# A transformer block on one core: the front from host-transposed inputs, with row factors applied behind the products

## The edit

The host hands over x and the memory also transposed (`xT`, `memT`). `hT_hi`/`hT_lo` and `mT_hi`/`mT_lo` are made from these by ScalarE and VectorE, with the gains but without the rows' factors `rstd`. The factors are applied behind the products: for q, k, mk and xq inside their own norms, for v and mv at the eviction, for cu as a squared row broadcast by a TensorE product (`r_rows`), for the gates and the conv branch in the operations that read the products. The forget logits are made from two stacked weight parts in 16 products, transposed first and then given factor and bias. The loads are put in another order: halves of xT and piece 0 in turn, then piece 1, x, piece 2, memT, piece 3; the memory's rows follow piece 5, the gates' biases step 12 instead of step 2.

```diff
-    jobs = [(-1, "hT", g) for g in range(4)]
-    jobs += [(0, "logit_f", 0)]
-    jobs += [(1 + g // 2, "mT", g) for g in range(4)]
+    jobs = [(0, "logit_f", 0)]
...
+    jobs += [(10, "r_rows", 0)]
...
+            xT = xT_d.rearrange("p (k s) -> p k s", k=KD)
+            for h, loaded in ((0, raw_half_loaded), (1, raw_loaded[0])):
+                ks = slice(h * KD // 2, (h + 1) * KD // 2)
+                sp.dma_start(xT_raw[:, ks], xT[:, ks]).then_inc(xT_loaded[h], 16)
+                sp.dma_start(raw[0][:, 2 * h:2 * h + 2], piece_source(0)[:, 2 * h:2 * h + 2]).then_inc(loaded, 16)
+            load_piece(1)
             for t in range(NT):
                 sp.dma_start(x1[:, t], x_d[t * P:(t + 1) * P, :]).then_inc(x_loaded[t], 16)
...
+            load_piece(2)
+            sp.dma_start(memT_raw[:].rearrange("p k s -> p (k s)"), memT_d).then_inc(memT_loaded, 16)
+            load_piece(3)
...
+                if p == 5:
+                    for t in range(NT):
+                        sp.dma_start(mem_tok[:, t], mem_d[t * P:(t + 1) * P, :]).then_inc(mem_loaded[t], 16)
...
+            def hi_of(raw_T, hi, gains, g, done):
+                for k in (2 * g, 2 * g + 1):
+                    ins = nc.scalar.activation(hi[:, k], raw_T[:, k], ACT.Copy, scale=cols[:, gains + k:gains + k + 1])
+                ins.then_inc(done, 1)
...
+            def lo_of(raw_T, hi, lo, gains, g, hi_ready, done):
+                dve.wait_ge(hi_ready, g + 1)
+                for k in (2 * g, 2 * g + 1):
+                    ins = nc.vector.scalar_tensor_tensor(lo[:, k], raw_T[:, k], cols[:, gains + k:gains + k + 1],
+                                                         plain_f32(hi[:, k]), ALU.mult, ALU.subtract)
+                ins.then_inc(done, 1)
...
+                if kind == "cu":
+                    rows = JOB["r_rows", 0]
+                    dve.wait_ge(aux_free[rows % 4], rows // 4 + 1)
+                    block_done(dve, b)
+                    for i in range(2):
+                        ins = nc.vector.tensor_tensor(conv_cu[:, 2 * i:2 * i + 2],
+                                                      banks[i][:].rearrange("p (c s) -> p c s", c=2),
+                                                      r_row_2[:].unsqueeze(1).to_broadcast([P, 2, SEQ]), ALU.mult)
+                    ins.then_inc(block_free[n % 2], 1)
...
-                        nc.vector.tensor_tensor(gate[:, t], banks[t][:], bias_gate[b[1]][:, b[2] * W:(b[2] + 1) * W],
-                                                ALU.add).then_inc(gate_biased, 1)
+                        nc.vector.scalar_tensor_tensor(gate[:, t], banks[t][:], rstd[:, STAT[0] + t:STAT[0] + t + 1],
+                                                       bias_gate[b[1]][:, b[2] * W:(b[2] + 1) * W],
+                                                       ALU.mult, ALU.add).then_inc(gate_biased, 1)
...
+                if step - 1 in MT_STEPS:
+                    for g in range(2):
+                        lo_of(memT_raw, mT_hi, mT_lo, C_GM, 2 * MT_STEPS.index(step - 1) + g, mT_hi_done, mT_lo_done)
...
                     for k in range(KD):
-                        for c, (a, w) in enumerate(((hT_hi, wf_hi), (hT_lo, wf_hi), (hT_hi, wf_lo))):
-                            ins = nc.tensor.matmul(bank[0:FOX_H, 0:SEQ], w[:, k], a[:, k],
-                                                   start=(k == 0 and c == 0), stop=(k == KD - 1 and c == 2))
+                        for c, a in enumerate((hT_hi, hT_lo)):
+                            ins = nc.tensor.matmul(bank[0:2 * FOX_H, 0:SEQ],
+                                                   wf_parts[:, k].rearrange("p a h -> p (a h)"), a[:, k],
+                                                   start=(k == 0 and c == 0), stop=(k == KD - 1 and c == 1))
...
-            for t in range(NT):
-                pe.wait_ge(xs_ready, t + 1)
-                for g in range(4):
-                    for k in (2 * g, 2 * g + 1):
-                        ins = nc.tensor.transpose(aux[g][:, (k % 2) * SEQ + t * P:(k % 2) * SEQ + (t + 1) * P],
-                                                  xs[:, t, k * P:(k + 1) * P], ident[:])
-                    if t == NT - 1:
-                        ins.then_inc(aux_ready, 1)
```

More of the change, by code:

```diff
@@ L47 @@
 C_XQ, C_XK, C_FQ, C_FK, C_BF = 36, 37, 38, 39, 40
-NCOLS = 41
+NCOLS = C_BF + FOX_H
 R_NEG, R_POS, R_END = 64, 96, 104
 STAT = [0, 2, 4, 20, 36, 44, 52, 56]
+RSTD_ORDER = [0, 2, 3, 1, 4, 5]
+MT_STEPS = (1, 3)
 def blocks_and_pieces():
@@ L104 @@
 JOB = {(kind, arg): n for n, (_, kind, arg) in enumerate(JOBS)}
-SPLIT_JOBS = [n for n, (_, kind, _) in enumerate(JOBS) if kind in ("hT", "mT", "fox_y", "mem_y", "zT")]
+SPLIT_JOBS = [n for n, (_, kind, _) in enumerate(JOBS) if kind in ("fox_y", "mem_y", "zT")]
 SPLIT_NO = {n: i for i, n in enumerate(SPLIT_JOBS)}
@@ L142, in jobs_at, with hybrid_block @@
     return [(n, kind, arg) for n, (s, kind, arg) in enumerate(JOBS) if s == step]
-def hybrid_block(nc, x_d, mem_d, w_front, w_up, w_down,
+def hybrid_block(nc, x_d, mem_d, xT_d, memT_d, w_front, w_up, w_down,
                  cols_d, spread_d, wf_d, wr_d, b_gate, b_up, b_down, out):
@@ L161, in hybrid_block @@
         cols = sb("cols", [P, NCOLS], F32)
-        qcols = sb("qcols", [P, 2], F32)
+        qcols = sb("qcols", [P, 8], F32)
         spread = sb("spread", [P, NEXP], F32)
@@ L196, in hybrid_block @@
         tok = sb("tok", [P, 2, NT, W], F32, u)
+        start_mkT = u.at
         xqT = sb("xqT", [P, MEM_H, SEQ], F32, u)
         mkT = sb("mkT", [P, MEM_H, SEQ], F32, u)
+        memT_raw = sb("memT_raw", [P, KD, SEQ], F32, Region(nc, start_mkT, u.at))
         v_tok = sb("v_tok", [P, NT, W], F32, u)
@@ L207, in hybrid_block @@
         conv_u = sb("conv_u", [P, KB, SEQ + 2], F32, v)
+        r_row_2 = sb("r_row_2", [P, SEQ], F32, v)
         r = in_slots(4, 5)
@@ L219, in hybrid_block @@
         yT_lo = [sb("y_fox_lo", [P, KB, SEQ], F32R, last), y_conv_lo, sb("y_mem_lo", [P, KB, SEQ], F32R, r)]
+        mem_tok = sb("mem_tok", [P, NT, D], F32, in_slots(10, 11))
         bias_gate = [sb("bias_gate0", [P, D], F32, last), sb("bias_gate1", [P, D], F32, r),
@@ L239, in hybrid_block @@
         merged = sb("merged", [P, NT, D], F32, second_half[0])
-        xs = merged
+        xT_raw = sb("xT_raw", [P, KD, SEQ], F32, halves_of(6)[1])
         hT_lo = sb("hT_lo", [P, KD, SEQ], F32R, second_half[1])
@@ L248, in hybrid_block @@
         f_cols = sb("f_cols", [P, NT, R_END], F32, y)
-        f_tmp = sb("f_tmp", [FOX_H, 3, SEQ], F32, y)
+        f_part = sb("f_part", [2 * FOX_H, SEQ], F32, y)
+        f_tmp = sb("f_tmp", [P, 2, NT, FOX_H], F32, y)
         wf = sb("wf", [P, KD, FOX_H], F32, y)
-        wf_hi = sb("wf_hi", [P, KD, FOX_H], F32R, y)
-        wf_lo = sb("wf_lo", [P, KD, FOX_H], F32R, y)
+        wf_parts = sb("wf_parts", [P, KD, 2, FOX_H], F32R, y)
         f = Region(nc, start_m, top)
@@ L315, in hybrid_block @@
         x_loaded = [sem(f"x_loaded{t}") for t in range(NT)]
+        xT_loaded = [sem(f"xT_loaded{h}") for h in range(2)]
+        memT_loaded = sem("memT_loaded")
+        cols_loaded = sem("cols_loaded")
+        hT_hi_done = sem("hT_hi_done")
+        hT_lo_done = sem("hT_lo_done")
+        mT_hi_done = sem("mT_hi_done")
+        mT_lo_done = sem("mT_lo_done")
         mem_loaded = [sem(f"mem_loaded{t}") for t in range(NT)]
@@ L337, in hybrid_block @@
         squares = sem("squares")
+        forget_parts = sem("forget_parts")
         forget_neg = sem("forget_neg")
@@ L415, in block_done, with rstd_made @@
             eng.wait_ge(half_used, 2 * LAST_PIECE[b] + 2)
+        def rstd_made(eng, n):
+            eng.wait_ge(rstd_ready, RSTD_ORDER.index(n) + 1)
         def block_read(eng, b):
@@ L476, in load_piece @@
                 sp.dma_start(raw[p % 4][:], piece_source(p)).then_inc(raw_loaded[p % 4], 16)
+            xT = xT_d.rearrange("p (k s) -> p k s", k=KD)
[4 more added lines that the diff above has]
+            load_piece(1)
             for t in range(NT):
                 sp.dma_start(x1[:, t], x_d[t * P:(t + 1) * P, :]).then_inc(x_loaded[t], 16)
-            for h, loaded in ((0, raw_half_loaded), (1, raw_loaded[0])):
-                sp.dma_start(raw[0][:, 2 * h:2 * h + 2], piece_source(0)[:, 2 * h:2 * h + 2]).then_inc(loaded, 16)
-            for t in range(NT):
-                sp.dma_start(mem_sb[:, t], mem_d[t * P:(t + 1) * P, :]).then_inc(mem_loaded[t], 16)
+            load_piece(2)
+            sp.dma_start(memT_raw[:].rearrange("p k s -> p (k s)"), memT_d).then_inc(memT_loaded, 16)
+            load_piece(3)
             def load_chunk(slot, c, expert):
@@ L504, in load_run @@
                              src.rearrange("(p j) n -> p (j n)", p=P)).then_inc(slot_loaded[slot], 16)
-            for p in range(1, NP):
+            for p in range(4, NP):
                 load_piece(p)
+                if p == 5:
+                    for t in range(NT):
```

(191 more changed lines are left out.)

3 lines of the change are left out of this document (removed).

## The computation

```python
h = rms_norm(x, norm1_g)                    # x: 256 tokens x 1024
p = h @ w_in                                # q, k, v, forget logits, cu, cc, cb, xq, gates
q, k = rms_norm(q per head), rms_norm(k per head)
log_f = log_sigmoid(f_logit + b_forget)
y_fox = forgetting_attention(q, k, v, log_f)
y_conv = cb * causal_short_conv(cc * cu, conv_w)
mk, mv = split(rms_norm(mem, mem_norm_g) @ w_mem_kv)
y_mem = memory_cross_attention(rms_norm(xq), rms_norm(mk), mv)
z = sum over branches of sigmoid(gate + b_gate) * (y @ w_branch)
x1 = x + z @ w_out
out = x1 + moe(rms_norm(x1))                # top 4 of 32 experts, 1024 -> 2048 -> 1024, all float32
```

## The kernel as it stood

| what | value |
|---|---|
| time, median of 3 runs | 1175.18 us |
| the profiled execution's own time | 1174.54 us |
| span of its profile | 1172.8 us |
| TensorE (PE) busy | 1122.6 us, 96% |
| VectorE (DVE) busy | 390.0 us, 33% |
| ScalarE (ACT) busy | 275.6 us, 24% |
| mean of one `w_hi` activation (L726) / `w_lo` subtraction (L965) | 1057 ns / 1280 ns |

### One profiled run, no edit

How to read it: one execution, slowest core, us unless ns; L and a number is a source line. 1 busy time by engine, 2 the same in 40 slices (tenths; PEclk the granted TensorE clock), 3 DMA queues, 4 the chain that set the end, 5 groups by cost and what they waited for, 6 DMA issues and landing times.

```text
span 1172.8 us, 13610 instructions
## 1 busy us (share of the span) xinstructions
PE 1122.6 (96%) x5603; PEld 528.7 (45%) x5603; DVE 390.0 (33%) x719; ACT 275.6 (24%) x430; POOL 69.4 (6%) x88
## 2 busy tenths in 40 slices
PE   8999999999999999999999999999999999999987
PEld 7789988885333333333333333333333333333322
DVE  5767776663222222222222322222222212122212
ACT  6765364342111121111111111111111111011001
POOL 6424400000000000000000000000000000000000
PEclk9999999999999999999999999999999999999999
DMA  7564449988999999999999999999999999999996
GB/s 286 208 229 151 159 147 386 421 324 319 425 434 431 428 434 433 431 431 431 433 430 434 431 431 430 432 433 430 431 430 435 431 433 431 430 427 427 427 427 267
DMA packets 27971, 451.20 MB, mean 385 GB/s; under 512 B 3680, under 2 KB 3808, under 8 KB 7328
## 3 DMA queue, kind: packets, MB, share of 16 engines
q1 hardware_dynamic: 25920, 447.23, 90.6%
q10 hardware_dynamic: 2016, 3.48, 0.9%
HBM read 449.65 MB, written 1.05 MB: 384 GB/s over the span
## 4 chain that ended last, share of the span: by engine, by line
PE 71%; DMA 18%; DVE 4%; ACT 2%; issue 1%; another core or an unknown queue 1%; SPq 1%; POOL 0%; DVEq 0%; ACTq 0%; POOLq 0%
PE aux L1782 30%; DMA ring<-w_up_dram 17%; PE aux L1863 14%; PE acc L1584 11%; PE aux L1679 4%; PE acc L1577 3%; PE acc L1765 2%; DMA raw<-w_front_dram 1%; DVE w_lo L965 1%; PE aux L1689 1%; PE aux L1812 1%; SPq L494 1%; PE aux L1839 1%; DVE pick_w L1247 1%
## 5 line engine op out<-in xcount | busy, mean ns | idle before, releaser
L1782 PE MATMUL aux<-ring,xgT 128*64 128x512 f32 x2048 | 460.4, 599 | 27.2 <-DMA ring<-w_up_dram 25.4
L1782 PEld LDWEIGHTS aux<-ring,xgT 128*64 128x64 f32 x2048 | 147.3, 138 | 313.5 <-issue 261.8
L1863 PE MATMUL aux<-ring,aT 128*64 128x512 f32 x992 | 225.0, 595 | 0.5 <-DMA ring<-w_down_dram 0.5
L1327 DVE TENSOR_SCALAR glu<-aux 128x512 f32<-128x512 f32 x32 | 22.1, 692 | 372.5 <-PE aux L1782 372.5
L1863 PEld LDWEIGHTS aux<-ring,aT 128*64 128x64 f32 x992 | 68.0, 136 | 114.7 <-issue 113.0
L965 DVE TENSOR_TENSOR w_lo<-raw,w_hi 128x1024 fp32r<-128x1024 f32 x80 | 100.5, 1280 | 44.0 <-ACT w_hi L726 43.2
L906 ACT ACTIVATE sig<-glu 128x512 f32<-128x512 f32 x32 | 20.2, 630 | 393.1 <-DVE glu L1327 393.1
L726 ACT ACTIVATE w_hi<-raw 128x1024 fp32r<-128x1024 f32 x80 | 83.3, 1057 | 76.0 <-PE acc L1584 44.8
L915 ACT ACTIVATE y_hi<-aux,slot_w 128x512 fp32r<-128x512 f32 x31 | 21.3, 687 | 246.7 <-PE aux L1863 246.7
L1584 PE MATMUL acc<-w_hi,hT_hi 128*128 128x512 f32 x188 | 74.7, 397 | 1.6 <-DVE hT_lo L977 1.6
L1584 PE MATMUL acc<-w_lo,hT_hi 128*128 128x512 f32 x188 | 73.2, 389 | 0.0
(11 more groups left out here) (325 smaller groups left out, 1030.9 us busy)
## 6 DMA issues: line engine op xcount, KB each, us to landing
ring<-w_up_dram SPq DMA_DIRECT2D x48, 4096.0 KB, 47.7
ring<-w_down_dram SPq DMA_DIRECT2D x24, 4096.0 KB, 45.6
ring<-w_up_dram SPq DMA_DIRECT2D x29, 2048.0 KB, 45.5
raw<-w_front_dram SPq DMA_DIRECT2D x39, 1024.0 KB, 5.1
ring<-w_down_dram SPq DMA_DIRECT2D x11, 2048.0 KB, 15.0
ring<-w_up_dram SPq DMA_DIRECT2D x6, 1024.0 KB, 6.1
ring<-w_down_dram SPq DMA_DIRECT2D x12, 512.0 KB, 26.3
ring<-w_down_dram SPq DMA_DIRECT2D x4, 1024.0 KB, 7.5
```

The source lines that it names most:

```text
L1327: nc.vector.tensor_scalar(glu[:], bank_glu[:], LIMIT, None, ALU.min).then_inc(glu_ready, 1)
L1782: ins = nc.tensor.matmul(bank[64 * half:64 * half + 64, :], xgT[:, k], w_rows[:, c0 + half * W:c0 + (half + 1) * W], start=(k == 0), stop= ...
L1863: ins = nc.tensor.matmul(bank[64 * half:64 * half + 64, :], turned[:, j, 64 * ff_half:64 * ff_half + 64], w_rows[:, half * W:(half + 1) * ...
```

## Measured

New time over old: 1.0022, so close to no change.

The changed kernel took 1177.62 us (median, 1175.65 to 1179.62) against 1175.18 us: the ratio is 1.0022, with a 95% interval from 1.0016 to 1.0029. It is slower, by 2.4 us, where 6.3 us less was forecast.

What follows compares the result with a forecast made beforehand. The prediction took TensorE to bound the front and summed 3.2 + 1.6 + 0.9 - 0.4 + 1.0 = 6.3 us saved, giving 1168.9 us, range 1165.5 to 1172.

Steps and rivals of the forecast that it cites:

- TensorE bounds the front and hardly rests: Front of the kernel: from the first weight product at 11.49 us to about 266 us TensorE works about 253 us.
- the short waits that ScalarE and VectorE cause: Early front: the chain of waits runs through ScalarE and VectorE, but the waits they cause were called short.
- The later factors ride on operations that were there already: Behind the products: applying the rows' factors later was said to use existing operations; no time was given for it.
- The start, forecast at 8.3 us: First weight product on TensorE: transposed x needs no squares, factor or transposes before it; 3.2 us saved.
- the forecast 0.9 us less: Forget logits on TensorE: 16 products instead of 24, which took 2.81 us; 0.9 us saved.
- The memory's 16 transposes: Front of the kernel: these leave TensorE, eight of them having taken 0.79 us; 1.6 us saved.
- the waits on its remainder: TensorE's waits for the memory's remainder, 1.5 us, should mostly go; 1.0 us saved.
- The strongest way to a slower end: Longer early load list and extra statistics starve weight splits; pieces 1 to 8 each wait about 1 us more, near 1178 us.
- what the front saves would arrive almost whole: Expert stream behind the front: it starts earlier by what the front saves, so the gain arrives almost whole.
- the broadcast row of 0.45 us: Added TensorE work in the front: the broadcast row and its like give back about 0.4 us.

## Review

### Why the prediction was wrong

**The main cause.** The change lets TensorE reach the transposes of k 5.3 us earlier, but what they need comes no earlier. In the traces here ScalarE ran its operations in its program's order, and the forget gate's Exp and Ln stand in it ahead of the evictions of q and the squares of k. They did so before, but there they ran ahead of q's norm. The change moved the step behind the squares of q, and its input, on VectorE, behind the scaling of q and a weight split; the scaling waits for GpSimd's factor of q. So ScalarE stood idle for 6.59 us until 36.28 us, and TensorE then for 6.0 us (2.5 and 3.4). With that input made ahead of the scaling of q, and everything else as changed, the kernel took 1170.66 us instead of 1177.62; with Exp, Ln and what follows them put behind k's squares it took 1170.52. That is 7 us for the place of three short VectorE operations, and it turns the loss of 2.4 us into a gain of 4.4.

The Trainium skill, "TensorE: Matmul & The Clock Gate", section "Architectural detail: the array is 16× 32×32, not 1× 128×128", calls the queues of ScalarE and VectorE strictly first in, first out. The traces agree: ScalarE's four operations for the memory's parts began at 37.93 us where they stood behind the forget step, and at 29.41 us where they stood ahead of it.

**Where the time went**, by starts on TensorE in the profiles (us); the last two columns are the two repairs just named:

| start of | before | changed | forget step behind k's squares | its input earlier |
|---|---|---|---|---|
| first weight product | 11.49 | 8.78 | 8.79 | 8.88 |
| first transposes of k | 53.79 | 51.15 | 48.27 | 48.34 |
| first product of mk | 55.84 | 56.78 | 50.35 | 50.66 |
| first attention scores | 61.39 | 63.54 | 55.89 | 56.20 |
| transposes of x1, the front's end | 265.88 | 268.88 | 261.24 | 261.65 |
| span | 1172.8 | 1175.3 | 1167.9 | 1168.6 |

From the first product of mk (the memory's keys) to the first scores the changed kernel needs 6.76 us instead of 5.55, though TensorE waits for nothing there: 1.2 us of clock. In two stretches of its profile, the wait and what followed, the granted clock (the third column from the end, behind the five engines) was 0.75 and 0.58:

```profile
48.00:57.00 9.00, 3.02 (x20) 2.25 (x19) 7.23 (x6) 6.55 (x8) 8.39 (x9) 0.75 0.35 117
56.00:60.00 4.00, 3.94 (x13) 3.22 (x14) 3.33 (x3) 1.83 (x3) 2.20 (x2) 0.58 0.02 4
```

The first products start 0.43 us apart there instead of 0.23, so at 1.2 instead of 2.4 GHz for part of it. The Trainium skill, "TensorE: Matmul & The Clock Gate", section "HAM oscillation — how this bites in real kernels", describes such a fall of the clock after a wait of TensorE. This trace agrees, with 0.58 behind the waits of 2.5 and 3.4 us. Without these waits the clock stayed at 1.00 and the stretch took 5.54 us in both repaired kernels.

**Point by point.**

- That TensorE bounds the front and hardly rests was true of the kernel before. The step that failed was to read the short waits that ScalarE and VectorE cause as room, so that an earlier TensorE would end earlier. The chain through ScalarE, VectorE and GpSimd already ended just in time: TensorE waited only 0.20 us for it before the change. A chain that ends just in time has no slack, though the wait at its end looks short. It would have had to move forward with TensorE; the squares of k moved from 43.28 to 43.80 us instead, and the two waits at the transposes of k took 6.0 us where nothing was counted.
- "The later factors ride on operations that were there already" left out that the forget step itself was moved, from ahead of q's norm to behind it, and so priced the new order at nothing. That new order is what put the 6.59 us of waiting right ahead of q's evictions and k's squares.
- The start, forecast at 8.3 us, came at 8.78. The forecast's own terms, half of piece 0 landed at 6.5 us and 1.0 and 1.3 us for its two parts, add up to 8.8: the slip was in the addition, and it put 0.5 us too much into the saving. A wait of 0.96 us for the second half of piece 0 was not foreseen.
- The forget logits took 1.87 us (15.64 to 17.51) instead of 2.81, the forecast 0.9 us less. Transposing them, in eight products instead of two, took 0.98 us (28.53 to 29.51) instead of 0.22; the forecast had no term for it. The memory's 16 transposes left TensorE as forecast, and the waits on its remainder went whole (1.5 us, where 1.0 was counted).
- The strongest way to a slower end was named as starved weight splits, 1 us on each of pieces 1 to 8. The time that it gave, 1178 us, is near the measured one by luck: the mechanism was another, as TensorE lost its time at one join. With the squares of the memory's rows alone moved out of the way the kernel took 1176.83 us, with half of the memory's rounded parts alone made earlier 1176.69: under 1 us less than the changed kernel, with intervals that overlap its own.
- That what the front saves would arrive almost whole at the end held both ways: the front's end moved by +3.0 us and the span by +2.5; with the forget step behind k's squares by -4.6 and -4.9.
- Even with the forget step behind k's squares, the change gives 4.6 us where 6.3 were forecast. Up to the first scores that kernel is 5.5 us ahead; then a wait for the attention's probabilities (`prob`) of 1.26 instead of 0.65 us and the broadcast row of 0.45 us take about 1 us back.

### What to carry to other kernels

When a change makes the busiest engine arrive earlier, follow the chain of every join that it meets and ask whether that chain starts earlier too; a wait of 0.2 us at a join here meant that the chain had no slack, not that it was harmless. When work is moved, look at what stands behind it in the order of each engine it runs on: here a short operation with a late input held up all that stood after it on ScalarE. Three VectorE operations of 0.17 us each, made while VectorE waited for GpSimd anyway, were worth 7 us.

### What the runs showed of the hardware

In the changed kernel a power over 128x16 elements on GpSimd took 3.04 us, over 128x2 elements 0.72 us; it is a long link in the chains of q's and k's norms. Waits of similar length on TensorE did not always cost the clock: with 0.9 and 3.4 us of wait at the transposes of k (the memory's parts made earlier) the granted clock between 50 and 60 us was 0.83, with 1.0 and 3.0 us (the memory's squares made later) it stayed at 1.00. What decides there was not tried.
